# A hybrid decoder step on one core: prompt attention by pairs of heads, and the state-space layer pipelined by a quarter

**Profile.** How to read it: one execution, slowest core, us unless ns; L and a number is a source line. 1 busy time by engine, 2 the same in 40 slices (tenths; PEclk the granted TensorE clock), 3 DMA queues, 4 the chain that set the end, 5 groups by cost and what they waited for, 6 DMA issues and landing times.

```text
span 2526.9 us, 25527 instructions
## 1 busy us (share of the span) xinstructions
PE 1978.4 (78%) x8405; PEld 1131.3 (45%) x8406; DVE 911.3 (36%) x2218; ACT 682.6 (27%) x1036; POOL 212.9 (8%) x245
## 2 busy tenths in 40 slices
PE   3599994758975525998779869999962678999994
PEld 1355553536431113776446444444432344444443
DVE  2401228571628896543322330000026950000004
ACT  1301221103626633542210222122224131222222
POOL 0000000000130010003410000000020001000002
PEclk9699995557995556998889879999975778999996
DMA  6200001001147730005730078963241027678416
GB/s 229 110 0 4 5 5 29 5 10 20 34 132 271 270 126 1 1 1 200 249 125 0 2 268 288 363 224 138 83 143 52 5 93 275 223 262 322 157 50 222
DMA packets 150635, 315.66 MB, mean 125 GB/s; under 512 B 29693, under 2 KB 96761, under 8 KB 144393
## 3 DMA queue, kind: packets, MB, share of 16 engines
q1 hardware_dynamic: 114241, 186.04, 21.3%
q0 software_dynamic: 27088, 94.87, 10.9%
q10 hardware_dynamic: 9216, 33.56, 3.2%
HBM read 365.69 MB, written 48.58 MB: 164 GB/s over the span
## 4 chain that ended last, share of the span: by engine, by line
PE 46%; DVE 11%; DMA 3%; ACT 3%; issue 2%; POOL 1%; DVEq 0%; ACTq 0%; SPq 0%; POOLq 0%
PE ps L1973 18%; PE ps L1983 9%; PE ps L1712 5%; PE ps L1959 2%; PE ps L1628 2%; PE ps L1608 2%; DMA arena<-y_rows,slots 1%; PE ps L1919 1%; PE ps L1651 1%; DVE arena L2401 1%; PE ps L1618 1%; DVE arena L2078 1%; DVE arena L1403 1%; DVE hT L564 1%; PE ps L1672 1%
## 5 line engine op out<-in xcount | busy, mean ns | idle before, releaser
L1973 PE MATMUL ps<-arena,hT 128*128 x1024 | 454.5, 597 | 3.3 <-ACT hT L2030 3.3
L1973 PEld LDWEIGHTS ps<-arena,hT 128*128 128x128 f32 x1024 | 191.1, 192 | 221.4 <-issue 221.4
L1983 PE MATMUL ps<-arena,hT 128*128 x512 | 230.5, 593 | 2.3 <-ACT arena L2043 2.3
L2176 DVE TENSOR_TENSOR hT<-hT,ps 128x256 f32<-128x256 f32 x64 | 27.0, 421 | 465.7 <-ACT hT L2037 465.7
L437 PE MATMUL ps<-arena,hT 128*128 128x512 f32 (+5 forms) x576 | 171.2, 458 | 1.2 <-ACT arena L522 1.2
L1983 PEld LDWEIGHTS ps<-arena,hT 128*128 128x128 f32 x512 | 92.4, 190 | 95.5 <-issue 95.5
L2259 POOL DMA_INDIRECT hT<-h_rows,tok_of x64 | 60.1, 939 | 887.4 <-PE ps L1959 571.7
L437 PEld LDWEIGHTS ps<-arena,hT 128*128 128x128 f32 (+1 forms) x576 | 93.0, 182 | 74.3 <-issue 69.3
L2037 ACT ACTIVATE hT<-ps 128x256 f32<-128x256 f32 x64 | 24.6, 385 | 374.6 <-PE ps L1973 374.6
L1712 PE MATMUL ps<-hT,arena 128*128 128x352 f32 x384 | 115.9, 465 | 1.8 <-DVE hT L1848 1.8
L1386 ACT ACTIVATE arena<-arena,ints 128x768 f32<-128x768 f32 (+2 forms) x96 | 99.1, 1033 | 58.8 <-DVE ints L1433 46.6
(11 more groups left out here) (443 smaller groups left out, 2784.8 us busy)
## 6 DMA issues: line engine op xcount, KB each, us to landing
arena<-in_w_gate_dram SPq DMA_DIRECT2D x64, 1024.0 KB
arena<-in_w_up_dram SPq DMA_DIRECT2D x64, 1024.0 KB
arena<-in_w_down_dram SPq DMA_DIRECT2D x64, 1024.0 KB
arena<-in_w_ada_dram SPq DMA_DIRECT2D x40, 1024.0 KB, 5.0
y_rows<-arena ACTq DMA_DIRECT2D x64, 512.0 KB, 4.1
arena<-in_w_ada_dram SPq DMA_DIRECT2D x4, 2048.0 KB, 23.5
h_rows<-arena SPq DMA_DIRECT2D x16, 512.0 KB, 2.9
arena<-in_w_in_dram SPq DMA_DIRECT2D x1, 5408.0 KB, 29.9
```

The costliest lines, as they stand in the source:

```text
L1973: last = pe.matmul(ps[:, 2 + k % 2, :], v.xt[:, k % 2, d], v.w[:, bass.ds(slot + d * 512, 512)], start=(d == 0), stop=(d == DT - 1))
L1983: last = pe.matmul(ps[:, 5 + c, :], v.hidt[:, k % 2, f], v.w[:, bass.ds(slot + (4096 + f * D + c * 512), 512)], start=(f == 0), stop=(f == 1))
```

**Old kernel.**

- time, median of 3 runs: 2531.02 us (2527.75 to 2531.57)
- the profiled execution's own time, its span: 2528.79 us, 2526.9 us
- busy over the span: PE 78%, DVE 36%, ACT 27%
- S5 output products (L816 to L823): first quarter before 432 us, last from 565.95 us
- S5, 460 to 490 us: busy PE, DVE; clock: 18.20, 28.66 us; 0.56
- S5, 490 to 520 us: busy PE, DVE; clock: 15.61, 16.05 us; 0.61
- prompt attention, first score to last output transpose: 972.1 to 1160.8 us
- the same, 972 to 992 us: clock 0.50
- the same, 992 to 1119 us: clock 1.00
- the same, 1083 to 1119 us: busy PE, DVE, ACT: 36.00, 17.05, 18.48 us

**Computes.**

```python
bu = einsum('btgn,gpn->btgp', u, bb)               # 32 groups, 16 channels, 64 states
xs = scan(lambda x, bu_t: abar * x + bu_t, bu)     # complex, along t, from x0
y  = Re(einsum('btgp,gnp->btgn', xs, c)) + d * u   # then gelu, a GLU
...
s = einsum('btkgd,btnkd->btkgn', q, k_sel) * 64 ** -0.5   # 8 query heads, 2 key/value heads
s = where(valid, s, -inf)
o = einsum('btkgn,btnkd->btkgd', softmax(s), v_sel)
out = concat(y_s5, o) @ w_out
```

**Change tried.** In S5, `cap`, `ts` and `gs` become two buffers each. The input side of quarter q+1 (`inputs`, `turn_input`, `drive`) runs ahead of quarter q's output, and the response of q+1 is put between the two halves of that output. The products over 64 rows (one group's states) are issued in turns for rows 0 to 63 and rows 64 to 127, into different PSUM banks; the small output moves to partitions 32 to 39.
In the attention, a step is a pair of heads, one of each key/value head. Scores take 64 rows each, without padding. The product with v is turned round: v (64 columns) is the stationary operand and the 128 probability columns move, into partitions 0 to 63 or 64 to 127. The output so comes out transposed; the reciprocals of the row sums are spread over partitions by a product of ones with a diagonal matrix. `w_out`'s second half is loaded in the matching order of rows.

```diff
+    v.cap = [m.at(CAP, 2, 4, 9, GN), raw[:, 1792:2944]...]
+    v.ts = [m.at(TS, 8, 128), raw[:, 2944:3968]...]
+    v.gs = [m.at(GS, 8, 128), m.rstd[:, 0:1024]...]
...
+        for j in js:                                   # tensor_s5, output(q, js)
+            for h, rows in halves:
+                pe.matmul(big[h], v.ut[:, 8 * q + 2 * j + h], ts[:, 2 * j + h], start=True, stop=False)
+            for c in range(2):
+                for h, rows in halves:
+                    pe.matmul(big[h], v.sx[rows, c, j, 0:128], cap[rows, c, j, 1:9]...)
...
+    tensor_s5_output_rows(pe, m, s, v, 0)
+    turn_input(0)
+    drive(0)
+    response(0)
+    for q in range(NQ):
+        if q + 1 < NQ:
+            tensor_s5_output_rows(pe, m, s, v, q + 1)
+            turn_input(q + 1)
+            drive(q + 1)
+        output(q, (0, 1))
+        if q + 1 < NQ:
+            response(q + 1)
+        output(q, (2, 3))
...
+    inputs(0)                                          # vector_s5
+    rotations(0)
+    outputs(0)
+    responses(0)
+    for q in range(NQ):
+        dve.wait_ge(s["pe_w"], q + 1)
+        cmul(... v.z ..., conj=True)
...
+        if q + 1 < NQ:
+            inputs(q + 1)
...                                                     # the scans
+        if q:
+            dve.wait_ge(s["pe_y"], q)
+        cmul(... v.sx ..., last=(s["dve_sx"], q + 1))
+        if q + 1 < NQ:
+            rotations(q + 1)
+            outputs(q + 1)
...
+        if q + 1 < NQ:
+            responses(q + 1)
...
+    def products(n):                                   # tensor_attend, n is a pair of heads
+        i, g = n // 4, n % 4
+        if n:
+            pe.wait_ge(s["dve_s"], 2 * n)
+        for c in range(0, P * (i + 1), 512):
+            w = min(512, P * (i + 1) - c)
+            for hh in range(2):
+                rows = slice(64 * hh, 64 * hh + 64)
+                last = pe.matmul(ps[:, 2 * hh + c // 512, 0:w], m.allT[rows, Q_SLOT + g, i * P:(i + 1) * P],
+                                 m.allT[rows, K_SLOT, c:c + w], start=True, stop=True)
+        last.then_inc(s["pe_s"], 1)
...
+    def values(n):
...
+        for k in range(i + 1):
+            for hh in range(2):
+                last = pe.matmul(ps[64 * hh:64 * hh + 64, 6 + i % 2, g * P:(g + 1) * P], m.v[:, k, 64 * hh:64 * hh + 64], v.pt[n % 2][:, hh, k],
+                                 start=(k == 0), stop=(k == i))
...
+    for n in range(PAIRS + 2):
+        if n < PAIRS:
+            products(n)
+        if 1 <= n <= PAIRS:
+            turn(n - 1, 0)
+        if n >= 2:
+            if n % 4 == 1:
+                broadcast(n // 4 - 1)
+            values(n - 2)
+        if 1 <= n <= PAIRS:
+            turn(n - 1, 1)
```

More of the change, by code:

```diff
@@ L768, in tensor_s5, with turn_input @@
     last.then_inc(s["pe_steps"], 1)
-    for q in range(NQ):
-        if q == 0:
-            tensor_s5_output_rows(pe, m, s, v, 0)
+    def turn_input(q):
         pe.wait_ge(s["dve_bbp"], q + 1)
@@ L777, in tensor_s5, with drive @@
         last.then_inc(s["pe_bt"], 1)
+    def drive(q):
         pe.wait_ge(s["act_ws"], q + 1)
@@ L790, in tensor_s5 @@
                     g = 8 * q + 2 * j + h
-                    rows = slice(64 * h, 64 * h + 64)
[L792 to L796, removed]
+                    rows, at = slice(64 * h, 64 * h + 64), 32 * c + 8 * j
+                    last = pe.matmul(ps[rows, 7, at:at + 8], v.ws[:, c, j, rows], v.uts[:, g], start=True, stop=True)
@@ new lines, in drive, with response @@
+        last.then_inc(s["pe_w"], 1)
+    def response(q):
+        pe.wait_ge(s["dve_cap"], q + 1)
+        for j in range(4):
+            for c in range(2):
+                for h in range(2):
+                    rows = slice(64 * h, 64 * h + 64)
+                    last = pe.matmul(ps[0:GN, 3 + h, 128 * j:128 * j + 128], v.bb[rows, c, j],
+                                     v.cap[q % 2][rows, c, j, 0:8].rearrange("p t n -> p (t n)"), start=(c == 0), stop=(c == 1))
+        last.then_inc(s["pe_g"], 1)
@@ L797, in tensor_s5, with output @@
+    def output(q, js):
+        pe.wait_ge(s["dve_sx"], q + 1)
+        pe.wait_ge(s["t_in"], 128 * (q + 1))
         if q:
             pe.wait_ge(s["act_y"], q)
[L799 to L804, removed]
@@ L805, in tensor_s5 @@
-        last.then_inc(s["pe_g"], 1)
+        cap, ts = v.cap[q % 2], v.ts[q % 2]
+        halves = [(h, slice(64 * h, 64 * h + 64)) for h in range(2)]
+        for j in js:
+            big = [ps[:, h, 128 * j:128 * j + 128] for h in range(2)]
+            small = [ps[32:32 + NB, 3 + h, 64 * j:64 * j + 64] for h in range(2)]
+            for h, rows in halves:
+                pe.matmul(big[h], v.ut[:, 8 * q + 2 * j + h], ts[:, 2 * j + h], start=True, stop=False)
+            for c in range(2):
+                for h, rows in halves:
+                    pe.matmul(big[h], v.sx[rows, c, j, 0:128], cap[rows, c, j, 1:9].rearrange("p t n -> p (t n)"),
+                              start=False, stop=(c == 1))
+            for h, rows in halves:
+                pe.matmul(small[h], v.uts[:, 8 * q + 2 * j + h], ts[:, 2 * j + h, 64:128], start=True, stop=False)
+            for c in range(2):
+                for h, rows in halves:
+                    last = pe.matmul(small[h], v.x0t[rows, c, 4 * q + j:128:16], cap[rows, c, j, 1:5].rearrange("p t n -> p (t n)"),
+                                     start=False, stop=(c == 1))
@@ L806, in tensor_s5 @@
+        if js[-1] == 3:
+            last.then_inc(s["pe_y"], 1)
+    tensor_s5_output_rows(pe, m, s, v, 0)
[3 more added lines that the diff above has]
+    for q in range(NQ):
         if q + 1 < NQ:
             tensor_s5_output_rows(pe, m, s, v, q + 1)
-        pe.wait_ge(s["dve_sx"], q + 1)
-        pe.wait_ge(s["t_in"], 128 * (q + 1))
[L811 to L824, removed]
@@ L996, in vector_s5 @@
     ch.mark(dve.tensor_copy(v.x0t.rearrange("p c e -> p (c e)"), ps[:, 7, 0:256]), s["dve_x0"], 1)
-    ch(dve.memset(v.ts, 0.0))
+    for x in v.ts:
+        ch.go(dve.memset(x, 0.0))
     ch(dve.memset(v.sx[:, :, :, 0], 0.0))
@@ L1002, in vector_s5, with inputs @@
     t4 = [v.tmp[i][:, 0:512].rearrange("p (j e) -> p j e", j=4) for i in range(4)]
-    for q in range(NQ):
+    def inputs(q):
         js = slice(4 * q, 4 * q + 4)
@@ L1022, in vector_s5, with outputs @@
                  w[0], w[1], [x[:, :, 0:n] for x in t4])
+    def outputs(q):
+        js = slice(4 * q, 4 * q + 4)
         dve.wait_ge(s["pe_cc"], q + 1)
@@ L1035, in vector_s5, with responses @@
         ch.join()
[L1036 to L1039, removed]
+        if q >= 2:
+            dve.wait_ge(s["pe_y"], q - 1)
+        cap = v.cap[q % 2]
+        ch.go(dve.tensor_tensor(cap[:, 0], t576[0], t576[1], ALU.subtract))
+        ch.mark(dve.scalar_tensor_tensor(cap[:, 1].rearrange("p j t n -> p (j t n)"), v.tmp[2], -1.0, v.tmp[3], ALU.mult, ALU.subtract),
                 s["dve_cap"], q + 1)
         ch.join()
+    def responses(q):
+        skip, gs = v.tmp[0][0:GN, 0:128].rearrange("p (g n) -> p g n", g=8), v.gs[q % 2]
+        tt(skip, m.ident[0:GN, 0:GN].unsqueeze(1).to_broadcast([GN, 8, GN]),
+           m.d_skip[:, 8 * q:8 * q + 8].unsqueeze(2).to_broadcast([GN, 8, GN]), ALU.mult)
+        dve.wait_ge(s["pe_g"], q + 1)
+        if q >= 2:
+            dve.wait_ge(s["t_in"], 128 * (q - 1))
+        for h in range(2):
+            ch(dve.tensor_copy(gs[0:GN].rearrange("p (j h) e -> p h j e", h=2)[:, h], ps[0:GN, 3 + h, :].rearrange("p (j e) -> p j e", j=4)))
+        ch.mark(dve.tensor_tensor(gs[0:GN, :, 0:GN], gs[0:GN, :, 0:GN], skip, ALU.add), s["dve_gs"], q + 1)
+    inputs(0)
[3 more added lines that the diff above has]
+    for q in range(NQ):
+        js = slice(4 * q, 4 * q + 4)
         dve.wait_ge(s["pe_w"], q + 1)
@@ L1045, in vector_s5 @@
         cmul(dve, ch, v.z[:, 0], v.z[:, 1], w[0], w[1], v.rt[:, 0], v.rt[:, 1], t4, conj=True)
[L1046 to L1065, removed]
         x0 = [v.x0t[:, c].rearrange("p (b j) -> p j b", b=NB)[:, js] for c in range(2)]
@@ L1077, in vector_s5 @@
                 ch(ins)
+        if q + 1 < NQ:
+            inputs(q + 1)
+        for c in range(2):
+            for j in range(4):
+                ch.go(dve.tensor_tensor_scan(v.z[:, c, j], v.kept[:, 2, 4 * q + j:4 * q + j + 1].to_broadcast([P, 128]), v.z[:, c, j],
+                                             0.0, ALU.mult, ALU.add))
+        ch.join()
+        if q:
+            dve.wait_ge(s["pe_y"], q)
+        cmul(dve, ch, v.sx[:, 0, :, 1:129], v.sx[:, 1, :, 1:129], v.z[:, 0], v.z[:, 1], v.rt[:, 0], v.rt[:, 1], t4,
+             last=(s["dve_sx"], q + 1))
+        if q + 1 < NQ:
+            rotations(q + 1)
+            outputs(q + 1)
+        for c in range(2):
+            ch(dve.tensor_copy(v.fin[:, c, js], v.sx[:, c, :, 128]))
+        if q + 1 < NQ:
+            responses(q + 1)
     ch.mark(dve.tensor_copy(v.fin[:, 0, 0:1], v.fin[:, 0, 0:1]), s["dve_steps"], step("dve_fin"))
@@ L1511 @@
```

(154 more changed lines are left out.)

91 lines of the change are left out of this document (21 added, 70 removed).

**Outcome.** Faster: a run takes 3.3% less time than it did.

The changed kernel takes 2447.14 us (median of 4 runs, 2446.6 to 2447.42) against 2531.3 us; the ratio is 0.9669, 95% interval 0.9653 to 0.9686. The profiled executions differ by 82.1 us in span (2526.9 to 2444.8).

A forecast was written before the change was run, and what follows sets the result against it. In S5 the engines take turns, with VectorE's work left to set the quarter; the attention is TensorE's. From 2531 us, 38 for S5 and 50 for the attention come off: 2443 us, 2412 to 2482 eight times in ten.

The forecast's parts named there:

- S5: both engines' waits go behind VectorE's work, a quarter takes about 36 us.: S5: with two buffers and inputs ahead, a quarter falls from 45.6 to about 36 us, saving 28 us over three.
- the forecast new wait of about 3.5 us for the response: S5: a new wait of about 3.5 us remains, since the response is asked for right after its table is made.
- The last quarter's wait for the DMA is hidden as well, some 3 us.: S5, last quarter: its DMA wait is hidden too, which with the other savings makes S5 give about 38 us.
- The last output falls from 22 to about 15 us, as row halves in turns overlap.: S5, last quarter: alternating halves cut 64-row products to about half, taking the output from 22 to about 15 us.
- TensorE's work in the attention falls by 70 us.: Attention: paired scores about 42 us, values about 45, transposes stay at 45, reciprocals 3 more; TensorE's work falls about 70 us.
- The forecast for the values: Attention: value products fall from 76.8 to about 45 us; twice the columns, but two halves at once and half the weights.
- Waits on VectorE give some 20 us back.: Attention: VectorE's two maxima stand between one pair's scores and the next; these waits give some 20 us back.
- the 50 us that remained in the sum: Attention: the net gain left from about 70 us less TensorE work after some 20 us of waits on VectorE.
- The clock as the way to a slower kernel: Attention: waits keep 1.2 GHz throughout, some 135 us of TensorE work becomes 265, time about 2570 us; slower 0.03.
- The sum ended with the attention.: Whole kernel: the sum 2531 - 38 - 50 = 2443 us has terms only for S5 and the attention.

**Why the prediction held, and the steps it had wrong.**

The main cause of the 84 us (2531.3 to 2447.14) is twofold. About 40 us are S5's, where the waits of both engines went behind VectorE's work: with the S5 part alone the kernel took 2490.7 us. The rest is the prompt attention, where pairs of 64-wide halves work in TensorE's array at once and the value products are turned round: TensorE's busy time there fell from 178.2 to 130.7 us and the attention from 190.6 to 142.5 us, less about 10 us that the samples' attention gave back. With the S5 part in place, the attention part is worth 42 us net. The forecast was 2443 us (2412 to 2482).

- *S5: both engines' waits go behind VectorE's work, a quarter takes about 36 us.* Held: 35.3 us, from 45.6, three of them 31 us where 28 were forecast. VectorE's waits of 6.75 and 6.64 us disappeared, and the forecast new wait of about 3.5 us for the response came as 3.0 us. With the output products issued group by group again, the period stayed at 35.1 to 35.3 us, so the pipeline and not the cheaper products sets it. No run tells what the second buffers and the new order of work give apart.
- *The last quarter's wait for the DMA is hidden as well, some 3 us.* This failed: TensorE's 14.3 us of waiting for the DMA before the last output are gone, but 9.3 us of waiting for VectorE stand in their place. In the kernel before VectorE had finished its part of that quarter at 564.3 us, only 1.6 us ahead of the DMA, so there was little to gain. From the start of the last response to the start of the last output it is 17.2 us, where it was 16.3.
- *The last output falls from 22 to about 15 us, as row halves in turns overlap.* Too small a step: it fell to 9.8 us. The overlap was as forecast (eight 64-row records in the 1.23 us of four), though it was read off a group with 16 stationary columns that ran at 2.4 GHz (60 ns a record, 113 at 1.2 GHz), beside 64-row records at 1.2 GHz. At 1.2 GHz throughout the block would have taken about 13.5 us, an estimate from its first quarter's 3.37 us; more than half of it ran at 2.4 GHz, and four 128-row records went from 1.22 to 0.71 us within it. S5 so gave 42 us where 38 were forecast.
- *TensorE's work in the attention falls by 70 us.* As a sum of groups it did: scores, transposes, value products and what spreads the reciprocals add up to 211 us before and 141 after. As time of the engine it did not: the groups overlap each other, 211 us of them lay in 178.2 us of busy time in a stretch of 190.6, and the engine's busy time fell by 47.4 us. With scores over all 128 rows the scores cost 74.7 us instead of 44.0 and the kernel 24 us more; with the value products of a pair issued head by head these cost 58.7 instead of 40.7 and the kernel 13 us more. The forecast for the values (45 us, measured 40.7) gave as reasons the overlap and the smaller weights, and the runs split them evenly, 18 us each (the 18 us of the smaller weights also hold the new order of heads). By the Trainium skill, "TensorEngine Tiling (Array Packing)", Key Properties, tiles operate independently and different ones can load weights and multiply in parallel. The 58.7 and 40.7 us of the same products without and with turns agree. For the turning round, the Trainium skill, "TensorE: Matmul & The Clock Gate", LDWEIGHTS, has the load's time grow with the stationary operand's columns. The traces agree in direction: a load of 128 columns took 201 ns in the mean, one of 64 columns 139 ns, and a record costs 133 ns with the first and 102 ns with the second, in spite of twice the moving columns.
- *Waits on VectorE give some 20 us back.* This failed, and the 50 us that remained in the sum came out by luck. TensorE's idle time in the attention did not grow (12.5 us before, 11.8 after), and its wait for VectorE before a pair's scores came to 3.5 us in all. The 22 us between 70 and 48 are not waiting but the overlap between groups: 33 us of the 211 were counted twice before, 11 of the 141 after. Adding score work confirms that TensorE still sets this stretch: 24.2 us more of busy time made it 24.3 us longer, and with value products head by head 17.6 us more made it 16.5 us longer.
- *The clock as the way to a slower kernel* didn't come: it stood at 0.50 up to 940 us and averaged 0.97 from there to 1067 us.
- *The sum ended with the attention.* This was the miss that cost the most time. The load of `w_out`, which the change splits into two transfers over 64 partitions, runs beside the first gathers of cached keys, and was not priced. The moved rate there fell from 374 to 261 GB/s at nearly the same DMA busy share (0.96 and 0.94), TensorE's first wait for keys grew from 4.2 to 9.8 us, and the samples' attention from 139.3 to 149.1 us. With one load over 128 partitions the rate was 376 GB/s, the wait 4.6 us, the stretch 142.4 us and the kernel 2441.3 us, 6 to 7 us faster. The rest of the 10 us lies within what that stretch varies by. The Trainium skill, "SBUF — State Buffer", Door 1: The DMA port swizzle, has bandwidth depend on how many of the 16 ports the partitions reach, and by its table partitions 0 to 63 reach eight of them. The lower rate goes the same way; that the ports are the cause was not tested apart from the number of transfers.

The forecast lies within 4 us of the result because its misses offset each other: about 4 us too little for S5 and 3 gained between it and the attention, against 2 too much for the attention and 10 not seen in the samples' attention. Within the attention, an overlap that was counted as work and waits that did not come cancelled as well.

**What to carry to other kernels.**

Price small operands in pairs: halves of 64 issued in turns cost, by these runs, about half of what they cost in sequence (S5's products over 64 rows), 0.6 of what they cost over all 128 rows (the scores) or 0.7 of what they cost in sequence (64 columns), and where one side has 64 columns, make it the stationary one. When a pipeline hides waits, the engine with the fewest left sets the period, and cheaper work elsewhere then shows only in the block that nothing hides, here the last. Before you add up groups of one engine, compare their sum with the engine's busy time over the stretch: what exceeds it is overlap, and a saving in the sum is then larger than the engine's. A change of layout reaches the loads of the next stage: price each transfer that it splits, above all one that runs beside others.

**What the runs showed of the hardware.**

- Of f32 products, at 2.4 GHz for most of the stretch (the mean granted clock was 0.93 to 0.95), a record with 128 stationary and 64 moving columns cost 133 ns of TensorE, one with 64 stationary and 128 moving columns 102 ns, and the latter in turns between two column halves 71 ns (76.8, 58.7 and 40.7 us over 576 records). The overlap saved 31%, not half. In 50 us at a granted clock of 1.00 (1000 to 1050 us in both traces) it was 100 ns in sequence (22.0 us over 219 records) and 62 in turns (15.0 us over 240), 38%.
- The busy times of TensorE's groups overlap each other: in the kernel before, the groups of the attention were busy for 211 us in sum and the engine for 178.2 us.
- The DMA engines' busy share doesn't tell what they move: 0.94 with 261 GB/s and 0.96 with 376 GB/s, on the same gathers beside the same 2 MB in two halves or in one.
